# Paged softmax in quarters among the next batch's pages, root steps moved from GpSimd to VectorE, and a ring of 16 page groups instead of 14

### What does this kernel compute?

```python
def page_step(carry, p):
    phys = page_table[:, p]
    pos = p * PAGE_SIZE + jnp.arange(PAGE_SIZE)
    k, v = mla_keys(ckv_pool[layer, phys], kr_pool[layer, phys], pos, w_ukv, kh_norm)
    s = jnp.einsum('bqhd,bkhd->bhqk', q, k, preferred_element_type=F32)
    return update(carry, s, v), None          # running maximum, exp, sum and weighted values
```

### What was edited?

`AT` places the pieces anew. Scaling, maxima, subtraction and exponential are made in quarters (eight pages, 128x512) instead of halves, one quarter a page; the exponential of a quarter stands one page behind its subtraction. The Newton steps leave GpSimd: VectorE makes one at each of pages 3, 4 and 5, of three operations instead of four, two of them fused. The spread stands two pages behind the diagonal. Values are multiplied for two groups at a time at 24, 26, 28 and 30; keeping stands at 31, the fold at 33 and the addition at 34, so that `after` of one batch reaches three pages into the batch after next (`ended(p)` lists the batches with work at page p). R goes from 14 to 16, the buffers of squared rotary keys (KQ) from 4 to 3, and the program closes the tensors of `page_queries` before `paged`, which gives the room.

```diff
-    R, KR, KQ, CS = 14, 4, 4, 3
+    R, KR, KQ, CS = 16, 4, 3, 3
-    AT = {"key": 1, "scale": (7, 8), "biggest": (9, 10), "turn": 11, "maximum": 12, "spread": 12, "shift": (13, 14),
-          "values": tuple(16 + 2 * g for g in range(U))}
+    Q4 = NPG // 4
+    AT = {"key": 1, "guess": 2, "root": (3, 4, 5), "scale": (6, 7, 8, 9), "biggest": (10, 11, 12, 13), "turn": 14,
+          "maximum": 15, "spread": 17, "shift": (18, 19, 20, 21), "exp": (19, 20, 21, 22), "values": (24, 26, 28, 30),
+          "keep": 31, "fold": 33, "add": 34}
+    LAST = 35
...
+        def quarter(t, i):
+            return t[:, i * Q4:(i + 1) * Q4]
+
+        def ended(p):
+
+            return [(b, p - NPG * (b + 1)) for b in range(NB) if 0 <= p - NPG * (b + 1) < LAST]
...
 GpSimd
-                def roots(b):
-                    pool.wait_ge(keyed, b + 1)
-                    x, y = ss[:, b % 2], rk[:, b % 2]
-                    for n in range(3):
-                        step(pool, pool.tensor_tensor(ra[:, :, :], y, y, ALU.mult))
-                        step(pool, pool.tensor_tensor(ra[:, :, :], ra[:, :, :], x, ALU.mult))
-                        step(pool, pool.tensor_scalar(ra[:, :, :], ra[:, :, :], -0.5, 1.5, ALU.mult, ALU.add))
-                        step(pool, pool.tensor_tensor(y, y, ra[:, :, :], ALU.mult))
-                    pool.sem_inc(rooted, 1)
...
                 for g in range(NG):
                     if g % U == 0 and g:
-                        roots(g // U - 1)
                         if g // U + 1 < NB:
                             queries(g // U + 1)
...
-                roots(NB - 1)
 TensorE
-                        pe.wait_ge(exped, 2 * b + 2)
+                        pe.wait_ge(exped, 4 * b + 4)
...
                     if l in AT["values"]:
-                        values(b, AT["values"].index(l))
-                    if l == NPG - 1:
+                        for s in range(2):
+                            values(b, 2 * AT["values"].index(l) + s)
+                    if l == AT["fold"]:
...
-                for p in range(NPAGES + NPG):
-                    b, l = p // NPG, p % NPG
+                for p in range(NPAGES + LAST):
...
-                    if b >= 1:
-                        after(b - 1, l)
+                    for b, l in ended(p):
+                        after(b, l)
 ScalarE
-                    if l in AT["shift"]:
-                        half = AT["shift"].index(l)
-                        act.wait_ge(shifted, 2 * b + half + 1)
-                        act.activation(halves(s1[:, b % 2], half), halves(s1[:, b % 2], half), ACT.Exp).then_inc(exped, 1)
-                    if l == NPG - 1:
+                    if l in AT["exp"]:
+                        i = AT["exp"].index(l)
+                        act.wait_ge(shifted, 4 * b + i + 1)
+                        act.activation(quarter(s1[:, b % 2], i), quarter(s1[:, b % 2], i), ACT.Exp).then_inc(exped, 1)
+                    if l == AT["keep"]:
 VectorE
+                    if l == AT["guess"]:
                         step(dve, dve.tensor_scalar(y.bitcast(I32), x.bitcast(I32), 1, None, ALU.logical_shift_right))
                         step(dve, dve.tensor_scalar(y.bitcast(I32), y.bitcast(I32), -1, MAGIC, ALU.mult, ALU.add))
-                        dve.sem_inc(keyed, 1)
+                    if l in AT["root"]:
+                        t = ra[:, :, :]
+                        step(dve, dve.tensor_tensor(t, y, y, ALU.mult))
+                        step(dve, dve.scalar_tensor_tensor(out=t, in0=t, scalar=-0.5, in1=x, op0=ALU.mult, op1=ALU.mult))
+                        step(dve, dve.scalar_tensor_tensor(out=y, in0=t, scalar=1.5, in1=y, op0=ALU.add, op1=ALU.mult))
                     if l in AT["scale"]:
-                        half = AT["scale"].index(l)
-                        dve.wait_ge(rooted, b + 1)
+                        i = AT["scale"].index(l)
                         dve.wait_ge(rope_added, U * (b + 1))
-                        part = halves(s, half).rearrange("p g (h q) -> p (g h) q", q=NT)
+                        part = quarter(s, i).rearrange("p g (h q) -> p (g h) q", q=NT)
...
+                    if l in AT["biggest"]:
+                        i = AT["biggest"].index(l)
+                        if i == 0 and b >= 1:
                             dve.wait_ge(max_turned, b)
+                        if i < 3:
+                            step(dve, dve.tensor_tensor(mg[:, :, :], quarter(s, 0) if i == 0 else mg[:, :, :],
+                                                        quarter(s, i + 1), ALU.max))
+                        else:
+                            n = Q4 // 2
+                            while n:
+                                step(dve, dve.tensor_tensor(mg[:, 0:n, :], mg[:, 0:n, :], mg[:, n:2 * n, :], ALU.max))
+                                n //= 2
+                            dve.sem_inc(mg_made, 1)
...
                     if l in AT["shift"]:
                         dve.wait_ge(spread, b + 1)
-                        part = halves(s, half)
-                        dve.tensor_tensor(part, part, over(po[:, P:P + HQ], 1, HALF), ALU.subtract).then_inc(shifted, 1)
-                    if l == NPG - 1:
+                        part = quarter(s, AT["shift"].index(l))
+                        dve.tensor_tensor(part, part, over(po[:, P:P + HQ], 1, Q4), ALU.subtract).then_inc(shifted, 1)
+                    if l == AT["add"]:
 program
-                        QS = c.sb(even, "QS", [QKD, HM, NS], F32, "right")
+                        QS = c.sb(sample, "QS", [QKD, HM, NS], F32, "right")
...
                 page_queries(c, d, QS, wk, WQ, qhl, QR, M, ACC, table, rotp)
+                sample.close()
                 paged(c, d, WQ, qhl, QR, M, ACC, table, rotp)
```

More of the change, by code:

```diff
@@ L1301, in paged @@
     NPAGES = NG * GP
-    R, KR, KQ, CS = 14, 4, 4, 3
+    R, KR, KQ, CS = 16, 4, 3, 3
     IN = 2 * GP * 16
-    HALF = NPG // 2
     MAGIC = 0x5F3759DF
     WIDE = HM // 2 * NOPE
-    AT = {"key": 1, "scale": (7, 8), "biggest": (9, 10), "turn": 11, "maximum": 12, "spread": 12, "shift": (13, 14),
-          "values": tuple(16 + 2 * g for g in range(U))}
+    Q4 = NPG // 4
[3 more added lines that the diff above has]
+    LAST = 35
     with ExitStack() as ctx:
@@ L1337, in paged @@
         (rotated, kr_turned, krT_kept, roped, rope_added, turned, high_kept, low_kept, expanded, squared, scores_kept,
-         summed, keyed, keys_summed, rooted, queries_in, mg_made, max_turned, diag_made, spread, corr_in, corr_made,
+         summed, keys_summed, queries_in, mg_made, max_turned, diag_made, spread, corr_in, corr_made,
          shifted, exped, valued, values_kept, folded, added, prepared) = (
@@ L1341, in paged @@
                 "rotated", "kr_turned", "krT_kept", "roped", "rope_added", "turned", "high_kept", "low_kept",
-                "expanded", "squared", "scores_kept", "summed", "keyed", "keys_summed", "rooted", "queries_in",
+                "expanded", "squared", "scores_kept", "summed", "keys_summed", "queries_in",
                 "mg_made", "max_turned", "diag_made", "spread", "corr_in", "corr_made", "shifted", "exped", "valued",
@@ L1348, in bank @@
             return pc[((GP + 1) * g + j + 1) % 2]
-        def halves(t, half):
-            return t[:, half * HALF:(half + 1) * HALF]
+        def quarter(t, i):
+            return t[:, i * Q4:(i + 1) * Q4]
+        def ended(p):
+            return [(b, p - NPG * (b + 1)) for b in range(NB) if 0 <= p - NPG * (b + 1) < LAST]
         with nc.Block() as block:
@@ L1597, in after @@
                     if l in AT["scale"]:
-                        half = AT["scale"].index(l)
-                        dve.wait_ge(rooted, b + 1)
+                        i = AT["scale"].index(l)
                         dve.wait_ge(rope_added, U * (b + 1))
-                        part = halves(s, half).rearrange("p g (h q) -> p (g h) q", q=NT)
+                        part = quarter(s, i).rearrange("p g (h q) -> p (g h) q", q=NT)
                         step(dve, dve.tensor_tensor(part, part,
-                                                    over(halves(y, half).rearrange("p g h -> p (g h)"), 2, NT), ALU.mult))
@@ L1604, in after @@
-                    if l == AT["biggest"][0]:
-                        if b >= 1:
+                                                    over(quarter(y, i).rearrange("p g h -> p (g h)"), 2, NT), ALU.mult))
+                    if l in AT["biggest"]:
+                        i = AT["biggest"].index(l)
+                        if i == 0 and b >= 1:
                             dve.wait_ge(max_turned, b)
-                        n = NPG // 4
-                        step(dve, dve.tensor_tensor(mg[:, :, :], s[:, 0:n], s[:, n:2 * n], ALU.max))
-                        step(dve, dve.tensor_tensor(mg[:, :, :], mg[:, :, :], s[:, 2 * n:3 * n], ALU.max))
@@ L2050, in program @@
             with ExitStack() as even:
+                sample = even.enter_context(ExitStack())
```

(6 more changed lines are left out.)

### What does the profiler show before the change?

How to read it: one execution, slowest core, us unless ns; L and a number is a source line. 1 busy time by engine, 2 the same in 40 slices (tenths; PEclk the granted TensorE clock), 3 DMA queues, 4 the chain that set the end, 5 groups by cost and what they waited for, 6 DMA issues and landing times. The chain is left out here.

```text
span 2271.1 us, 30750 instructions
## 1 busy us (share of the span) xinstructions
PE 1855.0 (82%) x10530; PEld 1543.0 (68%) x10530; DVE 1049.9 (46%) x1950; ACT 752.8 (33%) x1574; POOL 364.9 (16%) x602
## 2 busy tenths in 40 slices
PE   4999992669599976887978879788388599999399
PEld 4977971435377755876877778677276588988287
DVE  4100005846567663555454555545321655566421
ACT  5211114315223212443433434334110444545410
POOL 1000001113100002323134232340100312221000
PEclk9999995879659987999999989999699699999799
DMA  4201110120100012311212112120132301110321
GB/s 127 61 26 32 30 59 16 17 68 13 39 1 1 1 40 63 85 36 49 69 27 74 45 40 77 35 59 22 40 130 93 96 22 42 42 42 21 114 76 64
DMA packets 128585, 113.06 MB, mean 50 GB/s; under 512 B 47665, under 2 KB 112002, under 8 KB 128322
## 3 DMA queue, kind: packets, MB, share of 16 engines
q1 hardware_dynamic: 128018, 111.14, 16.9%
q10 hardware_dynamic: 432, 0.20, 0.0%
HBM read 97.54 MB, written 13.76 MB: 49 GB/s over the span
## 5 line engine op out<-in xcount | busy, mean ns | idle before, releaser
L1455 PE MATMUL pg_k<-keys_queries,latents_high 128*128 128x288 f32 x2048 | 393.2, 315 | 0.0
L1455 PEld LDWEIGHTS pg_k<-keys_queries,latents_high 128*128 128x128 f32 x2048 | 310.2, 197 | 0.5 <-issue 0.4
L1570 DVE TENSOR_REDUCE ss<-sq_p 128x8 f32<-128x512 f32 x256 | 175.2, 685 | 230.7 <-ACT sq_p L1520 229.8
L1897 PE MATMUL rg_z<-x_odd_high,rg_w_parts 128*128 128x364 f32 (+1 forms) x960 | 242.3, 332 | 14.6 <-POOL rg_w_parts L188 14.6
L1520 ACT ACTIVATE sq_p<-pg_k 128x512 f32<-128x512 f32 x256 | 153.2, 598 | 265.3 <-PE pg_k L1455 265.3
L1455 PE MATMUL pg_k<-keys_queries,latents_low 128*128 128x288 f32 x1024 | 225.3, 302 | 0.0
L1897 PEld LDWEIGHTS rg_z<-x_odd_high,rg_w_parts 128*128 128x128 f32 x960 | 171.5, 189 | 16.4 <-issue 15.9
L1455 PEld LDWEIGHTS pg_k<-keys_queries,latents_low 128*128 128x128 f32 x1024 | 171.5, 195 | 0.0
L1565 DVE TENSOR_TENSOR latents_low<-pg_c,latents_high 128x256 fp32r<-128x256 f32 x256 | 107.4, 420 | 119.4 <-ACT latents_high L1513 116.2
L1897 PE MATMUL rg_z<-x_odd_low,rg_w_parts 128*128 128x364 f32 (+1 forms) x480 | 158.4, 330 | 0.0
L1762 PE MATMUL out_py<-out_w_high,out_x_high 128*128 128x512 f32 x324 | 103.4, 401 | 47.0 <-DVE out_w_low L188 47.0
(11 more groups left out here) (347 smaller groups left out, 3311.3 us busy)
## 6 DMA issues: line engine op xcount, KB each, us to landing
cp<-in_cache_ckv SPq DMA_DIRECT2D x256, 128.0 KB, 2.0
w_even<-in_w_in_even SPq DMA_DIRECT2D x32, 256.0 KB, 2.6
wu<-in_w_in_odd SPq DMA_DIRECT2D x10, 512.0 KB, 4.0
wg<-in_w_in_odd SPq DMA_DIRECT2D x10, 512.0 KB, 5.0
out_w<-in_w_out_odd SPq DMA_DIRECT2D x10, 512.0 KB, 3.5
norm_xs<-in_x_p SPq DMA_DIRECT2D x8, 512.0 KB, 3.5
kr<-in_cache_kr SPq DMA_DIRECT2D x256, 16.0 KB, 1.8
out_w<-in_w_out_even SPq DMA_DIRECT2D x8, 512.0 KB, 3.3
```

What stands on the lines that cost most here:

```text
L1455: mm = pe.matmul(pk[p % 2][:, a, 0:WIDE + HQ // 2], w[:, p % CS, k, :], WQ[:, b % 2, k, s, a, :], start=(m == 0 and k == 0), stop=(m == 2 ...
L1570: dve.tensor_reduce(ss[:, p // NPG % 2, p % NPG, :], sq[:, p % 2, :, :], X, ALU.add).then_inc(summed, 1)
L1897: mm = pe.matmul(pz[z][:, j, 0:m], w[:, k, :], x[:, k, t0:t0 + m], start=(k == 0 and part == 0), stop=(k == KC - 1 and part == 2))
```

### How fast was the old version?

| | us |
|---|---|
| median of 3 runs (lowest, highest) | 2291.47 (2284.8, 2291.48) |
| profiled execution, device time | 2273.13 |
| its span, first to last instruction | 2271.1 |

### Faster or slower?

Faster: a run takes 4.3% less time than it did.

| | before | after |
|---|---|---|
| median us (lowest to highest) | 2291.47 (2284.8 to 2297.59) | 2190.61 (2184.52 to 2200.86) |
| profiled execution, span | 2271.1 | 2199.1 |
| paged stage in it, first to last instruction | 756.7 | 666.7 |
| everything else in it | 1514.4 | 1532.4 |

The changed kernel takes 0.9565 of the time of the one before (95% interval 0.9514 to 0.9616). Against 2218 predicted and a range of 2178 to 2246, the measured 2190.6 is 27 us less than forecast and inside the range. The paged stage is the code between two barriers that the change touches; its length here is from the first to the last instruction of `paged` in the profiled execution.

The account below looks back on a forecast made before the run. TensorE, busy 82%, bounds the kernel; only its waits and slow clock can be won. Per batch 66.4 + 7.7 + 1.3 + 5.6 + 0.8 = 81.8 us against 91.3; with the end, 70.5 less: 2221, stated 2218, range 2178 to 2246.

Parts of the forecast that it names:

- Waits: TensorE's waits for VectorE's low parts at pages 6 to 22, plus the maxima's turning: 5.6 us a batch.
- The four old waits named as going: TensorE's waits for GpSimd's keys (5.86 us), the diagonal (2.44), ScalarE's exponentials (1.43) and kept values (1.08) would vanish.
- the rule behind it: TensorE's wait at every fourth page grows linearly with VectorE's added work: 2.11 + (added - 2.56) us.
- Root steps: Newton steps on VectorE, three pieces at pages 3, 4 and 5, near 1.4 us each, fused operations 0.46.
- Rival B: VectorE dearer: fused operations 0.72 us, a root piece 1.95, a batch 84.2, time 2239 us; chance 0.19.
- The rule on halved throughput: VectorE's scalar_tensor_tensor with two non-bf16 SBUF sources runs at half throughput, about 0.7 us each; the prediction doubted it.
- the first term: Pages of one batch without softmax, taken from batch 0 of the paged stage: 66.4 us.
- The next two terms: TensorE's own work per batch: values 7.7 us; turn, spread and fold together 1.3 us.
- Rival A: Slack swallows the waits, TensorE waits for nothing: 76.2 us a batch, time 2181 us; chance 0.24.
- the 0.8: Slow TensorE clock after the 2.3 us wait, priced between no loss and 1.5 us: 0.8 us a batch.
- The end: Uncovered softmax behind the last page: roots on VectorE save 4.3 us, 4.0 less in all.
- Ring and buffers at nothing: Ring of 16, three us to spare, and three squared-key buffers instead of four cost TensorE no time.

Follow-up runs that it names:

- the kernel with both: Changed kernel with rotated keys turned into the PSUM bank of the rotary scores and pieces placed for that bank; 2141.8 us, 0.9421 of the time before.
- the root steps alone moved: Kernel before with only the Newton steps moved from GpSimd to VectorE, at pages 3, 4 and 5; 2232.4 us, ratio 0.9792.
- the experiment with 15: Changed kernel with a ring of 15 groups instead of 16; paged stage 741.1 us against 666.7, time 2267.6 us.
- the correction moved: Changed kernel with ScalarE's exponential of the correction at page 17 instead of 15; paged stage 659.5 us, time 2196.5 us.

### Why was the prediction right, and where it was off?

- **Waits.** Forecast for pages 6, 10, 14, 18, 22: 2.3, 0.9, 0.9 (and 0.3 for the maxima), 0.3, 0.9; measured 2.33, 1.06, 1.06 (and none), 0.80, 0.84. The four old waits named as going (5.86, 2.44, 1.43, 1.08) went. The sum, 5.6 forecast and 6.1 measured, was near, and the rule behind it only in part right: page 18 was ScalarE standing still, and the two pages ahead of a turning don't weigh alike. That it came close is in part luck: it was fitted to a pair of pieces and used on pairs, and for a single piece it gave 0.3 where 0.96 was measured.
- **Root steps.** 1.4 us a piece was right: two of the three take 1.37 start to start (1141.63 to 1143.00). The fused operations, bounded by 0.43 and 0.72 and put at 0.46, are 0.42 alone and up to 0.57 where GpSimd works on its keys:

```profile
1139.76 0.57 DVE L1594 SCALAR_TENSOR_TENSOR rk_p<-ra,rk_p 128x256 f32<-128x256 f32 x1
...
1142.54 0.42 DVE L1594 SCALAR_TENSOR_TENSOR rk_p<-ra,rk_p 128x256 f32<-128x256 f32 x1
```

  Rival B falls with it. The rule on halved throughput (the Trainium skill, Vector Engine (DVE) Microarchitecture Reference, Points that are easy to get wrong) does not hold for this form: a tensor_tensor of the same size has 0.41 to 0.43 us, and halved throughput would show as clearly more than that.
- **The batch: 81.8 forecast, 79.1 measured.** This is what failed in size, 2.7 us seven times, 18.6 us, and nearly all of it is the first term. The 66.4 of batch 0 are not bare pages: they hold TensorE's wait of 0.24 us at every fourth page and one of 0.35 for GpSimd. Bare pages are 64.0, 2.4 less. Five of the 0.24 were counted twice, since the five forecast waits are whole waits; at the others, pages 2, 26 and 30, nothing is waited for once values or a fold stand ahead. The next two terms were right. Against bare pages, the 11.86 us of four pages with four groups of values give 0.96 a group (0.9 only against pages with their wait), 7.7 us a batch. Turn, spread and fold lengthen the pages that they stand on, from one expansion's start to the next and without the waits, by 0.1, 0.5 and 0.55 us, 1.2 in all for the 1.3 forecast. The waits sum to 0.5 more than forecast. The clock was lost behind page 6 twice in seven batches, 0.5 us a batch and not 0.8. The last batch, up to its last sum, has one page interval less, which I had not taken off (0.3 on the mean). So a batch that keeps the clock is 64.0 + 7.7 + 1.2 + 6.1 = 79.0, and 79.1 is measured; without the waits it is 72.9, and the kernel with both takes 73.1. Rival A's 76.2 was too long by the same first term.
- **Clock.** The reading behind the 0.8, that 2.11 us of wait keep the clock and 0.86 and 2.44 together lose it, came from one batch. In the same trace batch 7 loses it at the end of the 2.11 us wait, which ends at 1529.01:

```profile
1528.80:1532.20 3.40, 3.19 (x14) 3.22 (x15) 2.37 (x5) 0.38 (x1) 0.32 (x1) 0.51 0.01 2
```

  Behind the 0.86 and 2.44 it fell in four of seven batches, and with the root steps alone moved, the same two waits in place, in one of seven.
- **The end.** 4.8 us less (34.3 to 29.5 from the last sum on), forecast 4.0.
- **Ring and buffers at nothing.** Right, with 3.8 us to spare; the experiment with 15 gives the price of its absence.
- **From profile to median.** The span fell by 72 where 70.5 were forecast, which is luck: two errors cancel, 90 less in the stage, 18 more elsewhere (the prompt attention alone makes 18). The medians fell by 101. Some 10 us of the 101 are thus outside the stage, and scatter of the part that the change does not touch can account for them: in the experiments' own runs the kernel before had medians of 2282.8, 2278.6 and 2275.9. The 27 us between forecast and measured time are the 19.5 by which the stage was missed, some 10 outside it, and the 3 by which 2218 lay under the worked-out 2221.

### What carries over to other kernels?

Where engines run hand-ordered programs, an added piece costs nothing or its full length depending on which iteration it stands in: find the iteration whose product another engine needs next, often where two uses share a buffer, and keep it bare. A tiny operation that waits on another engine is dearer than its own length, since everything behind it on its engine waits too (here 0.20 us held 1.8). And before costing waits one by one, subtract those that the undisturbed loop already has.

### What was not expected of the hardware?

An unchanged stage, the prompt attention, took from 223.7 to 243.9 us in twelve profiled executions, longest where the granted clock was lowest (0.74) and shortest at 0.81, and the difference of 20 us is more than several of the effects studied here. The same 2.33 us idle of TensorE at page 6 cost the 2.4 GHz clock in two of seven batches of the changed kernel, in five with the ring of 15, in six with single values and in none with the correction moved; what decides it is open. Interrupting a run of expansions (128x288 behind weights of 128 columns) by value matmuls (128x257 behind weights of 64) costs about 0.3 us for each time, with no wait shown: four more interruptions cost 1.2 us a batch, two fewer gave back 0.6. Which difference between the two kinds of matmul is at work is not shown.
